# Twelve gate and z tiles ahead of the end of a recursion, and transfers regrouped between two DMA queues

### Which function is being tuned?

```python
h = rms_norm(x, norm1)
proj = h @ w_in      # q,k,v (A) | z | a, b | q,k,v (B) | gate_a | gate_b
qa, ka, va = split(silu(causal_conv4(proj_qkv)))          # 4 heads of 128
o_a, s_new = gated_delta_rule(l2(qa), l2(ka), va, log_a, beta, s0)   # chunked, exact
o_a = rms_norm(o_a, gnorm_a) * silu(z)
# (B): dilated windows (128,1) (512,4) (2048,16), 3 groups x 4 heads of 64, softmax combined
o_b = sum(weights * [dilated_group_attention(qs, kv, window, dilation) ...])
merged = sigmoid(gate_a) * (o_a @ w_br_a) + sigmoid(gate_b) * (o_b @ w_br_b)
x = x + merged @ w_out
x = x + square(relu(rms_norm(x, norm2) @ w_up)) @ w_down
# outputs: rms_norm(x, final_norm), window caches, recurrence states, convolution rows
```

### What was edited?

EARLY grows from 8 to 12 tiles (four z, eight gate). The first eight keep bank work 2. The further ones use dense 0 and 1, the banks of the scores, and may be placed once the attention is over; at the end of the recursion, behind `osq`, the order goes on to at least two more tiles. Behind these stands the wait for the last state. In SyncE's queue, bias, caches and the sample state go behind the loads of three more tiles, and the outputs of keys and values behind those of some more. The eight scattered writes of the inverted blocks go from SyncE's queue to ScalarE's, at the last block step.

```diff
-FILLERS = 8
+BESIDE, FILLERS = 8, 12
-JOB_BANK = [6 if n in EARLY else {"q": n % 2, "z": 2 + n % 2, "gate": 2 + n % 2}.get(job[0], n % 4) for n, job in enumerate(JOBS)]
+JOB_BANK = [6 if n in EARLY[:BESIDE] else {"q": n % 2, "z": 2 + n % 2, "gate": n % 2 if n < EARLY.stop + 2 else n % 4}.get(job[0], n % 4) for n, job in enumerate(JOBS)]
...
-            run_to(EARLY.stop)
+            run_to(EARLY[BESIDE])
...
-        if not queries_left and todo[at[0]][0] in EARLY:
+        if not queries_left and todo[at[0]][0] in (EARLY if not attention else EARLY[:BESIDE]):
...
     order.append(("osq",))
     after_osq = len(order)
+    if not attention:
+        run_to(max(EARLY.stop, todo[at[0]][0] + 2))
...
-            elif step < 4:
-
-                made, to, of = (("tv_made", rows_t, tv), ("rv_made", rows_r, blk_a))[step - 2]
-                sp.wait_ge(sem(made), 1)
-                for b in range(NB):
-                    sp.dma_start(to[b].rearrange("i n j -> n i j"), of[NUH * b:NUH * b + NUH].rearrange("n (i j) -> n i j", j=BLK)).then_inc(sem("rv_out"), 16)
...
-            steps_at = {AQV: (-1,), AQV + 2: (0, 1), AQV + 8: (2, 3), AQV + 11: (4,)}
+            steps_at = {AQV: (-1,), AQV + 2: (0, 1), AQV + 11: (4,)}
...
-            (outputs k_own, v_own of the three groups: here, ahead of the loads)
             for w in range(Q0 + RAW, OUT):
                 load_tile(sp, w)
-                if w == Q0 + RAW + 1:
+                if w == Q0 + RAW + 6:
+                    (outputs k_own, v_own of the three groups)
+                if w == Q0 + RAW + 4:
                     for dst, name in ((bias_s, "bias_s"), (kc, "kc"), (vc, "vc")):
                         sp.dma_start(dst[:], a[name]).then_inc(sem("att_in"), 16)
                     sp.dma_start(state_s[:], a["s0"]).then_inc(sem("s0_in"), 16)
...
-            if p == 0 and j == EARLY.stop:
+            if p == 0 and j == EARLY[BESIDE]:
+
+                pe.wait_ge(sem("pts_made"), 2)
+            if p == 0 and j == EARLY.stop + 2:
 
                 pe.wait_ge(sem("s_made"), NU)
                 pe.wait_ge(sem("o_out"), 2)
...
-                    wait_emptied(pe, EARLY[-1])
+                    wait_emptied(pe, EARLY[BESIDE - 1])
...
+        def scatter_rows(act):
+            for made, to, of in (("tv_made", rows_t, tv), ("rv_made", rows_r, blk_a)):
+                act.wait_ge(sem(made), 1)
+                for b in range(NB):
+                    act.dma_start(to[b].rearrange("i n j -> n i j"), of[NUH * b:NUH * b + NUH].rearrange("n (i j) -> n i j", j=BLK)).then_inc(sem("rv_out"), 16)
...
+                elif ev == ("block", SUB + 8):
+                    scatter_rows(act)
```

More of the change, by code:

```diff
@@ L305, in ops @@
         if kind == "part":
-            before = [("S", SMPU), ("kd", SMPU)] if ev[2] == 0 and u == EARLY.stop else []
+            before = []
             if ev[2] == 0 and u in EARLY[1:]:
-                before = [("empty", u - 1)]
+                before = [("empty", u - 1 if u in EARLY[:BESIDE] else u - 2)]
             return [("pe", OWN * 4 / 2.4, before, ev)]
@@ L775, in program_sync @@
             sp.dma_start(dist[:], a["dist"]).then_inc(sem("dist_in"), 16)
[L777 to L787, removed]
             for w in range(Q0 + RAW, OUT):
                 load_tile(sp, w)
-                if w == Q0 + RAW + 1:
+                if w == Q0 + RAW + 6:
+                    wait_emptied(sp, job_no("av", 2, True))
+                    wait_emptied(sp, job_no("ak", 5, True))
+                    for g in range(3):
+                        own = (KEY0[g] + NKEY[g]) // P - 1
+                        sp.dma_start(o["k_own"][g], kT[g][:, :, NKEY[g] - P:NKEY[g] + TSEQ]).then_inc(sem("out_done"), 16)
+                        if g == 2:
+                            sp.wait_ge(sem("v_out"), 32)
+                            sp.dma_start(o["v_own"][g, 0:P], v_d[g][PRE:TP]).then_inc(sem("out_done"), 16)
+                        else:
+                            sp.dma_start(o["v_own"][g, 0:P], vA[:, own]).then_inc(sem("out_done"), 16)
+                        sp.dma_start(o["v_own"][g, P:OWN], vS[:, g]).then_inc(sem("out_done"), 16)
+                if w == Q0 + RAW + 4:
                     for dst, name in ((bias_s, "bias_s"), (kc, "kc"), (vc, "vc")):
```

### Where does the old version spend its time?

One profiled execution on the slowest core, in us unless ns is written; L12 is line 12 of the kernel. 1 busy time (PEld: TensorE's weight loads), 2 busy tenths in 40 slices (PEclk: granted clock), 3 DMA queues, 4 the chain that ended last, 5 costly groups with the idle time before them and its releaser, 6 DMA issues.

```text
span 562.1 us, 10322 instructions; the slowest of 8 cores (547.6 to 562.1 us)
## 1 busy us (share of the span) xinstructions
PE 510.8 (91%) x4351; PEld 482.0 (86%) x4351; DVE 253.3 (45%) x563; ACT 191.5 (34%) x446; POOL 67.0 (12%) x47
## 2 busy tenths in 40 slices
PE   1999999999998999783999999888989999999995
PEld 0778999999997989673778888768989999999995
DVE  2898558787877971014357634223051211110002
ACT  5823563565352131233365433226102211100001
POOL 0105033434430010120111111000000000000000
PEclk9999999999999999897899989977999999999998
DMA  8961128112145028959810002203999888878861
GB/s 215 285 138 41 36 45 221 39 38 58 38 131 153 36 68 154 297 136 208 263 38 2 2 11 97 83 20 98 281 334 352 285 296 293 294 266 283 285 213 38
DMA packets 42985, 86.76 MB, mean 154 GB/s; under 512 B 17868, under 2 KB 23932, under 8 KB 42748
## 3 DMA queue, kind: packets, MB, share of 16 engines
q1 hardware_dynamic: 38584, 80.26, 47.3%
q10 hardware_dynamic: 4356, 5.85, 4.0%
HBM read 81.13 MB, written 6.40 MB: 156 GB/s over the span
## 4 chain that ended last, share of the span: by engine, by line
PE 73%; DMA 13%; DVE 6%; ACT 4%; SPq 2%; POOL 1%; issue 1%; DVEq 0%; ACTq 0%; POOLq 0%
PE dense L894 27%; PE dense L887 21%; DMA wR<-in_wbig 9%; PE dense L877 6%; PE work L894 3%; DMA wR_late<-in_wbig 2%; PE dense L1024 2%; PE dense L1019 1%; PE dense L1013 1%; PE work L913 1%; DMA rc<-rows_r 1%; DVE wL L828 1%; ACT wH L820 1%; SPq L740 1%; POOL wL L824 1%
## 5 line engine op out<-in xcount | busy, mean ns | idle before, releaser
L887 PE MATMUL dense<-hH,wH 128*128 128x342 f32 (+3 forms) x288 | 93.3, 324 | 1.5 <-POOL wL L824 1.5
L887 PE MATMUL dense<-hL,wH 128*128 128x342 f32 (+3 forms) x288 | 91.7, 318 | 0.0
L887 PE MATMUL dense<-hH,wL 128*128 128x342 f32 (+3 forms) x288 | 91.6, 318 | 0.0
L887 PEld LDWEIGHTS dense<-hH,wH 128*128 128x128 f32 x288 | 54.8, 190 | 3.1 <-issue 2.2
L887 PEld LDWEIGHTS dense<-hL,wH 128*128 128x128 f32 x288 | 54.7, 190 | 0.2
L887 PEld LDWEIGHTS dense<-hH,wL 128*128 128x128 f32 x288 | 54.7, 190 | 0.0
L824 POOL TENSOR_TENSOR wL<-wR,wH 128x1024 fp32r<-128x1024 f32 x14 | 33.6, 2401 | 135.2 <-ACT wH L820 135.2
L1696 DVE SCALAR_TENSOR_TENSOR cv<-raw,cw_sb,cv 128x1031 f32<-128x1031 f32 x24 | 41.8, 1742 | 15.0 <-ACT cv L1239 14.5
L877 PE MATMUL dense<-wH,hH 128*128 128x256 f32 (+1 forms) x144 | 41.3, 287 | 7.0 <-DVE wL L828 7.0
L894 PE MATMUL dense<-hown,wR 128*128 128x132 f32 (+1 forms) x352 | 43.9, 286 | 0.9 <-DMA wR<-in_wbig 0.5
L894 PEld LDWEIGHTS dense<-hown,wR 128*128 128x128 f32 x352 | 42.7, 198 | 1.8 <-ACT gT L1210 1.4
(11 more groups left out here) (304 smaller groups left out, 907.3 us busy)
## 6 DMA issues: line engine op xcount, KB each, us to landing
wR<-in_wbig SPq DMA_DIRECT2D x86, 512.0 KB, 4.9
wR_late<-in_wbig SPq DMA_DIRECT2D x36, 512.0 KB, 4.9
rows<-in_x SPq DMA_DIRECT2D x4, 684.0 KB, 15.3
growb<-grow_d ACTq DMA_DIRECT2D x1, 1536.0 KB, 12.3
wR_late<-in_wbr SPq DMA_DIRECT2D x4, 384.0 KB, 7.4
wR<-in_wbr SPq DMA_DIRECT2D x4, 384.0 KB, 9.1
rows<-in_x SPq DMA_DIRECT2D x2, 688.0 KB, 7.3
out_win<-in_cw SPq DMA_DIRECT2D x2, 512.0 KB
```

The lines of the kernel that those rows point to most:

```text
L887: ins = PE.matmul(bank[0:m, 0:hi - lo], x, y[:, k, lo:hi], start=(k == 0 and t == 0), stop=(k == KD - 1 and t == len(terms) - 1))
```

### How long did it take before?

| | |
|---|---|
| runs | 563.81, 564.97, 588.36 us; median 564.97 us |
| profiled execution | 564.0 us, span of its slowest core 562.1 us (the cores: 547.6 to 562.1 us) |
| TensorE busy | 510.8 us, 91% of the span |
| VectorE, ScalarE, GpSimd busy | 253.3, 191.5, 67.0 us |
| DMA | 86.76 MB, mean 154 GB/s |
| chain that ended last | TensorE 73%, DMA 13%, VectorE 6%, ScalarE 4% |

### Did it help?

Faster: a run takes 2.7% less time than it did.

| | before | after |
|---|---|---|
| runs | 561.92, 563.81, 564.97, 588.36 us | 547.21, 548.5, 548.68, 581.82 us |
| median | 564.39 us | 548.59 us |
| span of the profiled execution | 562.1 us (cores 547.6 to 562.1) | 546.7 us (cores 540.2 to 546.7) |
| TensorE busy | 510.8 us, 91% | 506.7 us, 93% |

The ratio is 0.9726, 95% interval 0.9678 to 0.9775: about 15.5 us off (12.7 to 18.2).

A forecast was written before the change was run, and what follows sets the result against it. The prediction took TensorE to bound the kernel, busy 510.8 of 562.1 us. Its terms, 5 + 7 + 5 = 17 us off 565, gave 548 us, range 539 to 559.

The forecast's parts named there:

- the first 5: Last value projections: scatter on ScalarE brings weight tiles early, ending 7.0 us of waits; 5 us off after ScalarE's delays.
- the second term: First z tile: transfers it met go later, so its wait and half-clock work shrink; 7 of about 9 us off.
- the two culprits named: At the first z tile: outputs issued ahead of it; bias, caches and state right after it; 7 us together.
- the third term: End of recursion, 355 to 384 us: four more gate tiles, 7.2 us of work; idle slots and clock absorb perhaps 5.
- the stretch of weights: Behind the recursion, 400 to 424 us: weight stream at 0.99 of the DMA engines can give some back; no size.
- collide with the gate tiles: Part of strongest opposite case, in the recursion: with ScalarE's delays gives back 17 us or more, to 566; no own chance.

### Why was the prediction right, and where its steps were not?

It gave 548 us, by 5 us at the value projections, 7 us at the first z tile and 5 us at the end of the recursion, and the kernel took 548.59 us. That the two agree within 1 us is luck: of the 17 us that it took off, the first 5 are not there, and the other two terms came out at about 8 and 7 us where 7 and 5 were taken. Behind the second term one of the two culprits named was the right one, the third term's mechanism was as forecast, and the price set on the first was wrong.

**The main cause is the place of the outputs of keys and values in SyncE's queue.** With only these put back ahead of the loads of the z tiles, the changed kernel went from 0.9726 to 0.987 of the kernel before: 0.0144 of 564.39 us, about 8 us of the 15.5 (some 4.5 us either way by the intervals of the two ratios). Of the two stretches that gained, the one from the last value projection to the decay matmuls of unit 7 went from 105.8 to 114.1 us with it, as a mean of the cores, and TensorE's waits for z tiles (the first tiles that run inside the recursion) from 0.2 to 6.2 us.

- *What in the outputs costs.* The nine transfers take SyncE some 8 us to issue, and I first took that time for the cost. It is the smaller part. With fifteen small pieces in their place, which held SyncE even longer, the first z tile was issued 6.3 us later than with the whole change, but landed in a mean of 5.6 us, so that its work began only 1.6 us later, and the stretch was 108.3 us (2.5 of the 8.3 us). With the full outputs ahead it took 14.0 us, without them 9.6. With the outputs behind the first z tile, the second took 13.9 us instead of 8.7 and the ratio was 0.985; behind the fourth it was 0.9738. So a tile pays mostly for the output transfers that are ahead of it in its queue.
- *The clock adds to it.* After the idle wait for the tile TensorE's granted clock stood at 0.50, which is 1.2 GHz, and the first 16 matmuls of z work took 3.89 us; without the wait 2.07 us at 1.00, which is 2.4 GHz.
- *Its size.* The prediction took 7 us; 8 us were measured with the step taken back. Against the kernel before the stretch is 5.6 us shorter as a mean of the cores, and its longest core went from 114.8 to 107.5 us. The 7 us are not told from 8 by these.
- *Who was blamed.* The prediction named bias, caches and state, issued right behind the z tile, beside the outputs. That step was wrong: with these 1.9 MB back at their old place, outputs late, the ratio is 0.972, the same as with the whole change. They stood behind the second z tile, not the first. The third and fourth tile, behind them, landed in some 15 us instead of 7.4 and 7.3, but TensorE's waits for z tiles stayed at 0.5 to 0.7 us.

**The scatter on ScalarE's queue: 5 us predicted, none measured.** The prediction saw that ScalarE would be held for some 7 us with evacuations behind it, and still took 5 us for the tiles that come earlier. The tiles do come earlier: the waits of the value matmuls for split weights fell from 7.0 to 1.7 us. But the issues held ScalarE for 11.6 us, not 7.2, and ahead of them it stood 4.2 us at the scatter's wait for `tv`. So the evacuation of queries (the copy of a finished result out of its PSUM bank) ran at 221.26 us, where it had run at 206.84, and 4.4 us of TensorE's waits for it took the place. With the scatter alone put back on SyncE the ratio is 0.9725 against 0.9726; up to 2 us may hide there, 5 us do not. The step that failed is the price of the held engine: the prediction took off 2 of the 7 us for it, and it cost about all of them. The Trainium skill (DMA: Bandwidth & Descriptors, Issuing engines are not separate DMA queues) says that issuing from several engines saves only the sequencer's time to initiate a DMA. The trace agrees in that the move freed SyncE of 7.2 us of issues and the ratios show no other gain. The Trainium skill calls that time, in the same place, usually small beside the DMA. Here it was not: the second and third of the eight issues on ScalarE took 3.31 and 3.06 us, of 8.36 and 6.13 us from issue to landing.

**Four gate tiles and two behind `osq`: 5 us predicted, about 6.7 us measured.** With eight early tiles as before, and both queues as in the change, the ratio is 0.9844: 0.0118 of 564.39 us (some 3.7 us either way). The mechanism is the one predicted. Its size came out larger by the stretch too, which is 43.1 us with the change and 49.6 us with eight early tiles, as a mean of the cores. From the decay matmuls of unit 7 to the first branch matmul the same work took 50.1 us with 7.4 us of it idle on one core, and takes 43.8 us with 1.8 us idle. So 5.6 of these 6.3 us are idle slots filled, and 0.7 us is less busy time for the same matmuls, at a mean clock of 0.92 against 0.90. The prediction took 5 us of 7.2 for it, and let the rest only move.

**Nothing was given back behind.** It was feared that the stretch of weights, with DMA at 0.99 of its engines, would take some of the gain again. From the first branch matmul to the end the cores took 153.0 us before and 153.6 us after. Nor did the later caches and outputs collide with the gate tiles: from 272 us on no wait of TensorE for a tile of the ring of four was longer than 1.1 us, on any core.

By the single steps taken back, 8 + 6.7 + 0 is 14.7 of 15.5 us. The rest is inside the intervals of the ratios, about 0.5% each way. The sum is a rough one: with the outputs alone put back the stretch behind the value projections was 114.1 us, longer than the 111.4 us of the kernel before, so the steps do not simply add up. What stays open: why four of the cores, one of each pair 0-1, 2-3, 4-5, 6-7, took some 5 us longer there than the others in the kernel before (and seven of eight with the outputs alone put back), and which part of an output transfer (its 0.5 to 1 KB pieces or its writing) makes the tile behind it slow.

### What carries over to other kernels?

Put transfers that nobody waits for, outputs above all, behind the loads that are waited for in the same queue, and look at all of the loads close behind, not at the first alone: here 0.8 MB of outputs cost about 8 us ahead of the tiles and about 1 us behind the fourth. Before moving DMA issues from one engine to another, find what stands behind them there: here a wait for weights turned into a wait for an evacuation of about the same length. Independent tiles put in the idle slots of a serial recursion were worth here the idle time that they filled, 5.6 of 6.3 us on one core; they need a PSUM bank that is free at that time, here those of the scores once the attention is over.

### What did the runs show of the hardware that was not expected?

- The same four scattered writes of 128 KB took 2.85 us to issue from SyncE in the kernel before and 8.33 us from ScalarE in the kernel after, where single issues took up to 3.31 us. Whether that is the issuing engine or the weight tiles that SyncE now issues up to 207.62 us was not tried.
- The time from issue to landing of the first z tile, 512 KB, was a mean of 5.6 us with small pieces of the outputs ahead of it, 9.6 us with no outputs and 14.0 us with all of them. With the small pieces it was issued 6.3 us later than without outputs, and its work began only 1.6 us later.
- The DMA engines were as busy with outputs under way as without, and moved less. Busy time from 245 to 262 us on core 4 of the changed kernel with the outputs put back ahead of the z tiles, and on core 6 of the changed kernel as it is:

```profile
245.00:262.00 17.00, 13.32 (x118) 12.53 (x117) 5.78 (x18) 7.83 (x33) 3.17 (x4) 0.80 0.98 191
```

```profile
245.00:262.00 17.00, 14.05 (x152) 11.96 (x150) 10.96 (x25) 9.76 (x38) 3.23 (x4) 1.00 0.98 263
```

Both stand at 0.98 of the DMA engines' time, at 191 and 263 GB/s.
